# A decoder layer on one core: the output rows of the last expert pair summed by 0/1 products instead of scattered and loaded back

## The edit

TensorE's last pair becomes a copy of its code behind the loop, without the transposes of rows for a next pair; GpSimd's loop ends one pair earlier, so that the last pair gathers nothing ahead and scatters nothing. `y_rows` is filled with zeros by 16 writes of 512 KB during attention, from a zeroed tile. The 16 parts of `y_rows` are loaded by eight transfers of 1 MB during the last pair, each as soon as its weight buffer is free. VectorE builds three 0/1 matrices (row s of the block against token t) for A and for the two halves of B, adds the parts of token tiles 0 to 2 to `h`, and then the eight PSUM banks. TensorE multiplies `yA` and `yB` with the 0/1 matrices into the eight banks (two for each token tile) and adds the four parts of token tile 3 there by products with the identity.

```diff
@@ -103,6 +103,7 @@
     m.raw = at("weights_raw", arena, 8 * 2048)
     m.xg_a = at("gathered_parts", arena + 64 * K, 2 * KD * P, F32R)
     m.act_a = at("activation_parts", arena + 72 * K, 2 * KD * P, F32R)
+    m.lanes = at("last_lanes", arena + 64 * K, 3 * T)
     m.y_a = at("out_rows", arena + 80 * K, D)
     m.xg_b = at("gathered_small", arena + 88 * K, 4 * P)
     m.act_b = at("activation_small", arena + 90 * K, 4 * P)
@@ -711,7 +712,20 @@
     keptT = [sem("first_probT_kept"), sem("second_probT_kept")]
     pv_done, att_kept, ones_ok, rec = sem("pv_done"), sem("att_kept"), sem("ones_ready"), sem("row_sum_inverted")
 
+    zeros, zero_ok, rows_zero = m.w[:, 0:D], sem("zeros_ready"), sem("out_rows_zeroed")
     with nc.Block() as block:
+        @block.gpsimd
+        def _(pool):
+            nc.gpsimd.memset(zeros, 0.0).then_inc(zero_ok, 1)
+
+        @block.sync
+        def _(sp):
+            sp.wait_ge(zero_ok, 1)
+            rows = m.y_rows.rearrange("(n p) d -> p n d", p=P)
+            for n in range(TOPE * NT):
+                sp.dma_start(rows[:, n, :], zeros).then_inc(rows_zero, 16)
+            sp.wait_ge(rows_zero, 16 * TOPE * NT)
+
         @block.tensor
         def _(pe):
             MM = nc.tensor.matmul
@@ -1960,6 +1974,10 @@
         "small_activation_ready", "small_activationT_up", "small_activationT_ready", "small_out_up",
         "small_out_ready"))
     part_in, sum_ok = [sem(f"out_parts_loaded{t}") for t in range(NT)], sem("output_summed")
+    lane_ok, fin_up, part_sum = sem("last_lanes_known"), sem("last_rows_up"), sem("out_part_added")
+    parts_ok = sem("other_rows_scattered")
+    lane_id = m.nmx[:, 2:5]
+    lanes = m.lanes[:, :].rearrange("p (a t) -> p a t", a=3)
     stored, dch = sem("output_stored"), sem("moe_dve_step")
     turn, free = sem("gather_turn"), sem("out_rows_free")
     nblocks = dict(min_val=7, max_val=NE - 1)
@@ -2010,13 +2028,19 @@
                     sp.wait_ge(b_used, b * NS + (8 + j - 4 + 1))
                     sp.dma_start(raw8[:, j, :], gu(eN, j)).then_inc(m.raw_in[j], 16)
             rest(last, last * NS)
-            sp.wait_ge(scatA, last * 16 + 16)
-            sp.wait_ge(scatB, last * 16 + 16)
+            sp.wait_ge(free, last + 1)
+            sp.sem_inc(parts_ok, 1)
+            at = last * NS
+            for j in range(8):
+                if j < 4:
+                    sp.wait_ge(hi_ok, at + (8 + j + 1))
+                    sp.wait_ge(lo_ok, at + (8 + j + 1))
+                else:
+                    sp.wait_ge(b_used, at + (8 + j - 4 + 1))
+                t, k = j // 2, 2 * (j % 2)
+                sp.dma_start(parts[:, t, k:k + 2, :], y_dram[:, t, k:k + 2, :]).then_inc(part_in[t], 16)
             for t in range(NT):
-                for k in range(TOPE):
-                    sp.dma_start(parts[:, t, k, :], y_dram[:, t, k, :]).then_inc(part_in[t], 16)
-            for t in range(NT):
-                sp.wait_ge(sum_ok, t + 1)
+                sp.wait_ge(sum_ok, 2 * t + 2)
                 sp.dma_start(out3[:, t, :], h3[:, t, :]).then_inc(stored, 16)
             sp.wait_ge(stored, 16 * NT)
 
@@ -2044,7 +2068,7 @@
                 pool.wait_ge(turn, value)
                 G.tensor_tensor(m.nmx[:, 1:2], m.eps[:, 0:1], m.eps[:, 0:1], ALU.add).then_inc(turn, 1)
 
-            with pool.Fori(0, last + 1) as b:
+            with pool.Fori(0, last) as b:
                 pool.wait_ge(xA_up, b * 2 + 2)
                 pool.wait_ge(xB_up, b + 1)
                 pool.wait_ge(idx_ok, b + 2)
@@ -2062,8 +2086,8 @@
                 pool.wait_ge(scatA, b * 16 + 16)
                 pool.wait_ge(scatB, b * 16 + 16)
                 pool.sem_inc(free, 1)
-            pool.wait_ge(rowsA_in, last * 16 + 32)
-            pool.wait_ge(rowsB_in, last * 16 + 32)
+            pool.wait_ge(rowsA_in, last * 16 + 16)
+            pool.wait_ge(rowsB_in, last * 16 + 16)
 
         @block.tensor
         def _(pe):
@@ -2152,7 +2176,7 @@
             turn_rows(0)
             turn_small_rows(0)
             pe.wait_ge(ready, 1)
-            with pe.Fori(0, last + 1) as b:
+            def iteration(b, last):
                 pe.wait_ge(xA_hi, b * 2 + 2)
                 pe.wait_ge(xA_lo, b * 2 + 2)
                 pe.wait_ge(xB_ok, b + 1)
@@ -2184,11 +2208,35 @@
                 pe.wait_ge(actBT, b + 1)
                 for j in range(4):
                     small_out(j, b)
-                    if j == 0:
+                    if j == 0 and not last:
                         turn_rows(b + 1)
-                    if j == 1:
+                    if j == 1 and not last:
                         turn_small_rows(b + 1)
                 add_small_bias(bank[7], 4).then_inc(yB_up, 1)
+
+            with pe.Fori(0, last) as b:
+                iteration(b, False)
+            iteration(last, True)
+
+            def add_lane(n, src, at, a, first=False, final=False):
+                t, h = n // 2, n % 2
+                mm = MM(bank[n][:, :], lanes[:, a, t * P:(t + 1) * P], src[:, at:at + 512], start=first, stop=final)
+                if final:
+                    mm.then_inc(fin_up, 1)
+
+            pe.wait_ge(lane_ok, 3)
+            pe.wait_ge(yA_ok, last * 2 + 4)
+            for n in range(6):
+                add_lane(n, yA, 512 * (n % 2), 0, first=True)
+            pe.wait_ge(yB_ok, last + 2)
+            for n in range(6):
+                add_lane(n, yB, 0, 1 + n % 2, final=True)
+            pe.wait_ge(part_in[NT - 1], 32)
+            for n in (6, 7):
+                add_lane(n, yA, 512 * (n % 2), 0, first=True)
+                for k in range(TOPE):
+                    MM(bank[n][:, :], ident, parts[:, NT - 1, k, 512 * (n % 2):512 * (n % 2 + 1)], start=False, stop=False)
+                add_lane(n, yB, 0, 1 + n % 2, final=True)
 
         @block.scalar
         def _(act):
@@ -2381,16 +2429,22 @@
             with dve.Fori(0, last) as b:
                 iteration(b, False)
             iteration(last, True)
-            dve.sem_inc(dch, 1)
-            dve.wait_ge(dch, 1 + link.n)
-            link.n += 1
+            dve.wait_ge(hA_up, last * 4 + 4)
+            link(V.tensor_copy(lane_id[:, 0:2].unsqueeze(2), m.idx[:, :, bass.ds(last, 1)]))
+            link(V.tensor_scalar(lane_id[:, 2:3], lane_id[:, 1:2], 0.5, -0.5, ALU.mult, ALU.add))
+            link(V.tensor_scalar(lane_id[:, 1:2], lane_id[:, 1:2], 0.5, None, ALU.mult))
+            for i in range(3):
+                V.tensor_scalar(lanes[:, i, :], m.iota, lane_id[:, i:i + 1], None, ALU.is_equal).then_inc(lane_ok, 1)
+            for t in range(NT - 1):
+                dve.wait_ge(part_in[t], 32)
+                for k in range(TOPE):
+                    V.tensor_tensor(h3[:, t, :], h3[:, t, :], parts[:, t, k, :], ALU.add).then_inc(part_sum, 1)
+                    dve.wait_ge(part_sum, TOPE * t + k + 1)
             for t in range(NT):
-                dve.wait_ge(part_in[t], 16 * TOPE)
-                for k in range(TOPE):
-                    a = V.tensor_tensor(h3[:, t, :], h3[:, t, :], parts[:, t, k, :], ALU.add)
-                    if k < TOPE - 1:
-                        link(a)
-                a.then_inc(sum_ok, 1)
+                for half in range(2):
+                    dve.wait_ge(fin_up, 2 * t + half + 1)
+                    hh = h3[:, t, 512 * half:512 * (half + 1)]
+                    V.tensor_tensor(hh, hh, bank[2 * t + half][:, :], ALU.add).then_inc(sum_ok, 1)
 
 
 def build(nc, A, out):
```

## The program it belongs to

```python
D_MODEL = 1024; SEQ = 512; N_EXPERTS = 32; TOP_K_EXPERTS = 4; D_FF_EXPERT = 1024
h = h + jnp.concatenate([att, rw], axis=-1) @ w_out[l]
h = h + moe_ffn(rms_norm(h, norm2_w[l]), ...)

def moe_ffn(xn, router_w, router_b, w_gu, b_gu, w_dn, b_dn):
    top_val, top_e = lax.top_k(xt @ router_w + router_b, TOP_K_EXPERTS)
    gates = jax.nn.softmax(top_val, axis=-1)
    ...
    def expert_block(args):            # up to 128 rows of one expert
        hgu = xblk @ w_gu[e] + b_gu[e]
        glu = jnp.minimum(hgu[:, :D_FF_EXPERT], 7.0)
        lin = jnp.clip(hgu[:, D_FF_EXPERT:], -7.0, 7.0)
        return ((lin + 1.0) * glu * jax.nn.sigmoid(1.702 * glu)) @ w_dn[e] + b_dn[e]
    y = segment_sum(yb * row_g[:, None], row_tok, num_segments=n_tok + 1)[:n_tok]
```

## Where the time went without the edit

| what | value |
| --- | --- |
| median time | 1617.84 us |
| profiled execution, its own time | 1616.13 us |
| its span | 1614.4 us |
| busy share of the span: TensorE, VectorE, ScalarE, GpSimd | 90%, 61%, 42%, 18% |
| 1527 to 1578 us (last pair): TensorE busy, DMA engines' share | 50.08 of 51 us, 0.75 |
| 1578 us to the end: TensorE busy, DMA engines' share | 0 of 36.4 us, 0.75 |
| 1450 to 1510 us (in the loop): TensorE busy, DMA engines' share | 57.93 of 60 us, 1.01 |
| 200 to 240 us: TensorE busy, DMA engines' share | 32.22 of 40 us, 0.00 |
| packets of the instruction queue: whole span, from 1380 us on | 49 (0.80 MB), none |
| loads of weights: size, time from issue to landing | 1 MB, 12.7 us |

### Its profile

How to read it: one execution, slowest core, us unless ns; L and a number is a source line. 1 busy time by engine, 2 the same in 40 slices (tenths; PEclk the granted TensorE clock), 3 DMA queues, 4 the chain that set the end, 5 groups by cost and what they waited for, 6 DMA issues and landing times. The chain is left out here.

```text
span 1614.4 us, 26911 instructions
## 1 busy us (share of the span) xinstructions
PE 1451.6 (90%) x10237; PEld 954.5 (59%) x10237; DVE 988.9 (61%) x1308; ACT 671.1 (42%) x739; POOL 282.6 (18%) x242
## 2 busy tenths in 40 slices
PE   4999988989996399999999999999999999999990
PEld 4898853577754366566565564664665655646650
DVE  3589975765343867566565665675665656656744
ACT  4543354232213336346355354463463553544520
POOL 3002302314001012121121120220211211202200
PEclk9999998889997599999999999999999999999995
DMA  4222101000102589999999999999999999999976
GB/s 137 79 79 80 40 1 63 2 4 3 69 14 69 221 319 422 420 420 419 422 411 402 422 415 407 421 412 412 415 402 422 415 402 420 418 406 422 402 322 265
DMA packets 86195, 455.81 MB, mean 282 GB/s; under 512 B 13413, under 2 KB 27806, under 8 KB 36882
## 3 DMA queue, kind: packets, MB, share of 16 engines
q1 hardware_dynamic: 77808, 437.99, 67.2%
q0 software_dynamic: 7392, 16.79, 2.7%
q10 hardware_dynamic: 930, 0.10, 0.0%
HBM read 447.23 MB, written 16.78 MB: 287 GB/s over the span
## 5 line engine op out<-in xcount | busy, mean ns | idle before, releaser
L2276 DVE TENSOR_TENSOR weights_lo<-weights_raw,weights_hi 128x2048 fp32r<-128x2048 f32 x192 | 430.3, 2288 | 145.5 <-ACT weights_hi L2203 143.7
L2203 ACT ACTIVATE weights_hi<-weights_raw 128x2048 fp32r<-128x2048 f32 x192 | 357.8, 1905 | 44.8 <-DMA weights_raw<-in_exp_w_down 31.3
L2103 PE MATMUL bank<-weights_hi,gathered_parts 128*128 128x512 f32 x1024 | 256.8, 393 | 3.0 <-DVE gathered_parts L2283 3.0
L2123 PE MATMUL bank<-weights_raw,gathered_small 128*64 128x512 f32 x1024 | 230.3, 597 | 0.0
L2103 PEld LDWEIGHTS bank<-weights_hi,gathered_parts 128*128 128x128 f32 x1024 | 192.0, 189 | 52.3 <-issue 9.4
L2045 POOL TENSOR_TENSOR small<-small 128x1 f32<-128x1 f32 x48 | 57.2, 1192 | 821.8 <-DVE out_rows L2372 581.3
L2103 PE MATMUL bank<-weights_hi,activation_parts 128*128 128x512 f32 x512 | 138.3, 414 | 21.3 <-ACT weights_hi L2203 21.0
L2123 PEld LDWEIGHTS bank<-weights_raw,gathered_small 128*64 128x64 f32 x1024 | 69.3, 137 | 129.4 <-issue 125.5
L2103 PE MATMUL bank<-weights_lo,gathered_parts 128*128 128x512 f32 x512 | 137.3, 390 | 0.0
L2103 PEld LDWEIGHTS bank<-weights_hi,activation_parts 128*128 128x128 f32 x512 | 94.9, 195 | 54.7 <-ACT weights_hi L2203 30.6
L2123 PE MATMUL bank<-weights_raw,activation_small 128*64 128x512 f32 x512 | 120.4, 602 | 0.0
(11 more groups left out here) (458 smaller groups left out, 2075.6 us busy)
## 6 DMA issues: line engine op xcount, KB each, us to landing
weights_raw<-in_exp_w_gu SPq DMA_DIRECT2D x256, 1024.0 KB, 12.6
weights_raw<-in_exp_w_down SPq DMA_DIRECT2D x128, 1024.0 KB, 12.7
ring<-in_w_in SPq DMA_DIRECT2D x13, 1024.0 KB, 5.2
weights_raw<-y_rows SPq DMA_DIRECT2D x16, 512.0 KB, 9.7
w<-in_w_out SPq DMA_DIRECT2D x4, 1024.0 KB, 6.5
h<-in_x SPq DMA_DIRECT2D x4, 512.0 KB, 5.2
xn_rows<-xh SPq DMA_DIRECT2D x4, 512.0 KB, 2.6
out<-h SPq DMA_DIRECT2D x4, 512.0 KB, 6.1
```

The source lines that it names most:

```text
L2103: mm = MM(o[:, :], stationary, w[:, q, c0 + j * 512:c0 + (j + 1) * 512], start=first, stop=False)
L2123: mm = MM(o[SB * i:SB * (i + 1), :], stationary, w[:, 512 * i:512 * (i + 1)], start=first, stop=False)
L2203: C(w_hi[:, s % 4, :], raw8[:, j, :], ACT.Copy).then_inc(hi_ok, 1)
L2276: V.tensor_tensor(w_lo[:, s % 4, :], raw8[:, j, :], w_hi[:, s % 4, :].bitcast(F32), ALU.subtract).then_inc(lo_ok, 1)
```

## A guess before measuring

TensorE's 24 products (21.6 us), bank 7 (0.9) and the store (3.1) were to end the span at 1601.3 us, 13.1 earlier; with 1 us allowed each for zeroing and code fetch, the forecast was 1606.5 us, between 1602 and 1612.

## Measured

Faster: a run takes 0.84% less time than it did.

The changed kernel takes 1603.46 us (median of four runs, 1602.59 to 1604.48) against 1618.1 us (median of four), so the medians lie 14.6 us apart. The ratio on record, which is not simply the quotient of these two medians, is 0.9916 with a 95% interval of 0.9903 to 0.9928; of 1618.1 us that is 13.6 us less (11.7 to 15.7). The profiled executions took 1603.61 and 1616.13 us, with spans of 1601.9 and 1614.4 us, 12.5 us apart.

A forecast was written before the change was run, and what follows sets the result against it.

The forecast's parts named there:

- A tail of transfers and additions is taken away, and 24 products come in its place: End of the last pair: scatter, sixteen loads and four additions go, 24 TensorE products of 21.6 us come; span 13.1 us shorter.
- The sum: Whole tail of the last pair: the span would end at 1601.3 instead of 1614.4 us, 13.1 us earlier.
- A full float32 product costs 0.9 us: TensorE behind the small products: 0.9 us for each 128x512 float32 product, 21.6 us for 24, ending at 1597.3.
- Half of the 8 MB is loaded before the small products begin, and the rest lands near 1583 us: Loads of output parts in the last pair: 4 MB done early, 4 MB freed between about 1570 and 1575, at 3.0 us per MB.
- TensorE's 24 products in a row set the end: End of the last pair: products run from about 1575.7 to 1597.3, then bank 7 (0.9 us) and the store (3.1 us).
- VectorE does its part meanwhile: VectorE beside TensorE's products: twelve parts of 1.25 us from about 1571.5 to 1586.6, six banks of 0.7 us; only bank 7 left.
- The transposes that go are worth 1.9 us: Last small products on TensorE: two groups of transposes go, about 1.9 us with gaps, so they end at about 1575.7.
- A fetch of the copied code costs 1 us, or several times 12.7 us in the worst case: TensorE's last pair: some 64 KB of code through full engines, 1 us allowed; worst case, with slower attention, about 1626 us.
- The zeroing costs up to 1 us: Attention stage: writing 8 MB of zeros while DMA engines are nearly idle, nothing on its path, 1 us allowed.

## Afterwards

### Why the kernel became faster, and which steps of the prediction held

The main cause: before, nothing of the output sum could start until the last scatter had landed. The scatter (4.3 us from TensorE's end), 24.4 us of loads and 5.0 us of additions lay in a row behind 14 us in which the DMA engines were 0.10 busy. With `y_rows` zeroed beforehand and the last pair's rows kept on the chip, the loads can run during the last pair. With all of the change in place but the eight loads held back to the end of the last small products (the small expert's output products), the kernel took 1616.43 us against 1617.97 (ratio 0.9989, 0.9974 to 1.0003), and from a common point in the last pair on (the start of the bias rows that end the small expert's hidden products) it took 60.1 us, as the kernel before (60.1), where the changed kernel took 47.8. So all 12.3 us need the early loads, and the early loads need the other parts, which make `y_rows` readable. Those parts alone are worth nothing: without the scatter and the transposes the loads land 8.1 us earlier, and the 0/1 products behind them, with a slower start, take that back. Nor does it matter who adds the parts of token tile 3: with VectorE in place of TensorE's eight identity products the kernel took 1603.95 us, against 1603.46.

- **A tail of transfers and additions is taken away, and 24 products come in its place (held).** The sum was 13.1 us; the spans lie 12.5 us apart and the medians 14.6, and the measured ratio stands for 13.6 us (11.7 to 15.7).
- **A full float32 product costs 0.9 us (held).** The twelve 0/1 products of tiles 0 to 2 took 10.6 us, 0.88 us each, and those behind the landing 10.6 us for twelve. The Trainium skill, in "FP8 and Floating Point Precision", section TensorE Precision Notes, gives four passes through the array for true FP32; the trace agrees, as the chain of the changed kernel has 0.86 us for one float32 product of 512 columns and 0.45 us for two bf16 products of 512 columns, so one float32 product takes as long as 3.8 bf16 products.
- **Half of the 8 MB is loaded before the small products begin, and the rest lands near 1583 us (wrong).** The step took the time when a buffer is free for the time when its load can run. When the small products began, at about 1568 us, some 1.5 MB of the parts had been moved and not 4 (an estimate: 5.4 MB at 415 GB/s less 3.9 MB of weights); VectorE waited for tile 0's 2 MB until 1572.3 us, and the last load landed at 1587.48. Until about 1564 the DMA engines still had weights to move: the kernel before shows them 0.72 busy from 1555 to 1568, 9.4 us of 13. From there 8.4 MB in 23 us are 365 GB/s. The loads took 8.3 to 13.1 us from issue to landing, in a stretch where the DMA engines' share was 1.01 to 1.03 until 1583 us: they stood in a queue. Behind 1583 us the share fell to 0.60, 0.44, 0.26 and 0.05, so the last 4.5 us before the landing were not at full rate (see the last section). TensorE waited 1.5 us for it.
- **TensorE's 24 products in a row set the end (half right).** The last load's landing sets when the twelve products of tile 3 begin, and the first twelve only fill the time until then. In a kernel without six of those (1607.76 us) the load landed 11.8 us after the small products instead of 12.0, and the rest got no shorter. That the sum came out right is luck: the end of the first twelve products and the landing happen to lie only 1.5 us apart.
- **VectorE does its part meanwhile (held).** Its twelve additions of parts ended at 1587.59 us, forecast 1586.6, and only one addition, bank 7's, stood behind TensorE's last product.
- **The transposes that go are worth 1.9 us (held).** With only TensorE's last pair changed (1615.9 us) they shortened the small products from 22.88 to 20.97 us.
- **A fetch of the copied code costs 1 us, or several times 12.7 us in the worst case (did not come).** In the changed kernel the instruction queue moved two packets from 1380 us on (packets, MB, share of 16 engines):

```profile
q8 instruction: 2, 0.03, 0.1%
```

  That is 0.03 MB and not the 64 KB allowed for, and the first part of the last pair took 22.22 us with the new code (in the kernel where only TensorE's last pair was changed) and with the loop's. The Trainium skill, in "Runtime: NRT & Kernel Launch", section Instruction fetch mechanics, says that an engine fetches in blocks of 16 KiB ahead of its work, and that a taken branch out of the blocks at hand stalls it; two packets of 0.03 MB agree with the block, and no stall showed at the end of this loop.
- **The zeroing costs up to 1 us (did not come).** The sixteen writes take 18.4 us to issue in a stretch where the DMA engines went from a share of 0.01 to 0.40. From the last projection load to the start of the next stage's loads the kernel before took 87.2 us and the changed one 86.4; four kernels with the zeroing, which differ only behind this stage, spread from 86.4 to 88.0. The longest of them had a granted clock of 0.90 in this stretch and the others 1.00; the two kernels without zeroing had 0.97 and 0.94 and took 87.2 and 87.5 us, between the two. So nothing is left that could be put down to the zeroing.

The forecast of 1606.5 us was above the measured 1603.46 by these two allowances, 2 us, and by about 1 us because the 13.1 us were taken from the median of the kernel before, 1617.84 us, and the medians moved by 14.4 us from there, more than the 12.5 us between the traces.

### What to carry to other kernels

When a tail is scatter, wait, load and add, look for the engines' idle time just ahead of it. If the last contribution can be kept on the chip, and the rest of the sum made readable early (zeros where rows are still missing), the transfers move under the last compute. While the DMA engines are full, freeing buffers early moves the issue of a load more than its landing: take the bytes still queued ahead of it off the room first, from the DMA share of that stretch. And when compute is moved ahead of a wait, the point where the wait ends is the term to size, because here the work in front of it cost nothing and the work behind it counted in full.

### What the runs showed of the hardware

**A wait of 6.6 us halved the clock behind it.** In the kernel without six of the twelve products ahead of the landing of the last part load, TensorE was idle for 6.6 us, and the first ten instructions behind it took 6.6 us (1589.62 to 1596.19), against 4.6 us (1587.52 to 1592.08) in the changed kernel, where the wait was 1.5 us and the granted clock stayed at 1.00. With the part loads held back the idle time was 12.1 us, and the loss 1.8 us. The granted clock of the changed kernel around its wait (columns: stretch in us, its length, busy us and instructions of PE, PEld, DVE, ACT, POOL, the granted clock, the DMA engines' share and GB/s):

```profile
1586.00:1587.50 1.50, 0.00 (x0) 0.00 (x0) 1.47 (x2) 0.00 (x0) 0.00 (x0) 1.00 0.05 19
1587.50:1590.00 2.50, 2.48 (x6) 1.25 (x7) 2.47 (x5) 0.00 (x0) 0.00 (x0) 1.00 0.09 38
```

So the products of tiles 0 to 2, which cost no time of their own, also keep the clock up for those behind the wait.

**After a backlog the DMA engines run dry one after another.** The end of the last load in the changed kernel, and below it in the kernel whose loads start late, on idle engines (same columns; the second to last is the mean share of the 16 engines):

```profile
1583.00:1584.00 1.00, 1.00 (x3) 0.39 (x3) 0.97 (x2) 0.00 (x0) 0.00 (x0) 1.00 0.60 242
1584.00:1585.00 1.00, 1.00 (x4) 0.41 (x3) 1.00 (x1) 0.00 (x0) 0.00 (x0) 1.00 0.44 180
1585.00:1586.00 1.00, 0.99 (x3) 0.16 (x1) 0.97 (x2) 0.00 (x0) 0.00 (x0) 1.00 0.26 107
1586.00:1587.50 1.50, 0.00 (x0) 0.00 (x0) 1.47 (x2) 0.00 (x0) 0.00 (x0) 1.00 0.05 19
```

```profile
1593.00:1594.00 1.00, 0.00 (x0) 0.00 (x0) 0.97 (x2) 0.00 (x0) 0.00 (x0) 0.50 1.00 397
1594.00:1595.00 1.00, 0.00 (x0) 0.00 (x0) 1.00 (x1) 0.00 (x0) 0.00 (x0) 0.50 1.01 406
1595.00:1596.50 1.50, 0.01 (x1) 0.01 (x1) 1.43 (x3) 0.00 (x0) 0.00 (x0) 0.50 0.42 167
```

The 0.56 MB that were left at 1583 us would take 1.4 us at 409 GB/s, the rate from 1572.9 to 1583 us. By this estimate the load would have landed at 1584.4 us, ahead of the end of the twelve products at 1585.98, and TensorE would not have waited. Why the engines finish so far apart there was not tried.

**The stages far ahead of the change move the result.** The bias rows in the last pair that serve as the common point came at 1552.6, 1553.3, 1554.1 and 1556.3 us in kernels with the same code up to the last pair, and at 1554.4 and 1557.5 us in the two without zeroing. Part of the difference arises during attention, with the granted clock. The stretch in the changed kernel and in the one with six products less:

```profile
206.00:259.00 53.00, 43.35 (x456) 30.35 (x456) 39.95 (x111) 23.39 (x50) 0.24 (x2) 1.00 0.40 160
```

```profile
206.00:259.00 53.00, 47.42 (x456) 32.55 (x456) 39.02 (x105) 22.95 (x48) 0.00 (x0) 0.90 0.41 160
```

The same 456 instructions took 4.1 us more of TensorE's time at a clock of 0.90 than at 1.00, and the stage ended 1.1 us later. What makes the clock differ between executions was not tried. The differences ahead of the last pair are larger than most of the effects asked for here, which could be read only from a common point in the trace.
